# Macaron trunk with an mLSTM mixer: gate columns and the last norm's weights loaded behind x, and the first weight granules worked between the pieces of x

### What is the reference?

```python
h = h + 0.5 * swiglu_ffn(h, ffn_norm[0, 0], ffn_w_in[0, 0], ffn_w_out[0, 0])
u = rmsnorm(h, mix_norm[0])
h = h + mlstm_mixer(u, a_w_in[0], a_b_if[0], a_head_norm[0], a_w_out[0])   # gates: last 16 columns of a_w_in
h = h + 0.5 * swiglu_ffn(h, ffn_norm[0, 1], ffn_w_in[0, 1], ffn_w_out[0, 1])
return rmsnorm(h, final_norm)

def swiglu_ffn(x, g, w_in, w_out):
    a, b = jnp.split(rmsnorm(x, g) @ w_in, 2, axis=-1)
    return (jax.nn.silu(a) * b) @ w_out
```

### What does the change do?

GpSimd waits until the last piece of x has landed before it issues the gate columns and the bias. It issues the load of `final_gain` after it has kept the first residual sum (behind the first feed-forward part). ScalarE and VectorE take granule 0 right behind the first half of piece 0, granule 1 behind its second half, and granules 2 and 3 likewise with piece 1. TensorE multiplies granule 0 before it transposes piece 1, and granule 1 before piece 2.

```diff
@@ gpsimd
+            pool.wait_ge(x_landed[ND - 1], 16)
             for n in range(2 * KD // GKT):
                 k0, col = n // 2 * GKT, 2 * (NQ + NV) * COLS + n % 2 * HEADS
                 pool.dma_start(gw[:, n * F_AT:(n + 1) * F_AT].rearrange("p (k h) -> p k h", h=HEADS),
...
-            pool.dma_start(final_gain[:, :], final_norm.partition_broadcast(P))\
-                .then_inc(final_gain_landed, 16)
...
             for n in range(ND):
                 keep(R_H1 + n, n)
 
+            pool.dma_start(final_gain[:, :], final_norm.partition_broadcast(P))\
+                .then_inc(final_gain_landed, 16)
@@ tensor
             turn_x(0)
             pe.wait_ge(gains_ready, 1)
+            run(C_FFN[0], G_FFN[0], 0, 0, 1, GD, u_hi, u_lo, need=R_X)
             turn_x(1)
-            run(C_FFN[0], G_FFN[0], 0, 0, 1, GD, u_hi, u_lo, need=R_X)
+            run(C_FFN[0], G_FFN[0], 0, 1, 2, GD, u_hi, u_lo, need=R_X)
             turn_x(2)
-            run(C_FFN[0], G_FFN[0], 0, 1, 2, GD, u_hi, u_lo, need=R_X)
             turn_x(3)
             run(C_FFN[0], G_FFN[0], 0, 2, 6, GD, u_hi, u_lo, need=R_X)
@@ scalar
             for n in range(ND):
                 for half in range(2):
                     high_h(n, n, half, GAIN_FFN[0], aux[(2 * n + half) % len(aux)])
-                if n < 2:
-                    split(0, 2 * n, 2 * n + 2)
+                    if n < 2:
+                        split(0, 2 * n + half, 2 * n + half + 1)
```

### What does the profiler show before the change?

How to read it: one execution, slowest core, us unless ns; L and a number is a source line. 1 busy time by engine, 2 the same in 40 slices (tenths; PEclk the granted TensorE clock), 3 DMA queues, 4 the chain that set the end, 5 groups by cost and what they waited for, 6 DMA issues and landing times.

```text
span 1881.6 us, 24030 instructions
## 1 busy us (share of the span) xinstructions
PE 1861.5 (99%) x8408; PEld 1540.0 (82%) x8408; DVE 976.1 (52%) x1132; ACT 867.7 (46%) x972; POOL 36.5 (2%) x52
## 2 busy tenths in 40 slices
PE   7999999999999999999999999999999999999998
PEld 6888888888888888888888888888888888888886
DVE  5544444544545554555477655444455454544444
ACT  6444444444434443444445445444444444434443
POOL 2000000000000000000000000000000000000000
PEclk9999999999999999999999999999999999999999
DMA  7655555655555555556644456555555555555553
GB/s 238 199 192 189 190 190 189 189 186 191 183 195 190 189 185 195 162 179 191 190 142 150 159 187 190 194 189 188 189 189 188 190 189 187 191 192 191 195 195 135
DMA packets 180563, 350.06 MB, mean 186 GB/s; under 512 B 10848, under 2 KB 11040, under 8 KB 180256
## 3 DMA queue, kind: packets, MB, share of 16 engines
q1 hardware_dynamic: 179952, 348.17, 56.9%
q0 software_dynamic: 432, 1.18, 0.2%
q10 hardware_dynamic: 128, 0.03, 0.0%
HBM read 347.24 MB, written 2.10 MB: 186 GB/s over the span
## 4 chain that ended last, share of the span: by engine, by line
PE 99%; DMA 1%; SPq 0%; DVE 0%; ACT 0%; issue 0%
PE acc L337 95%; PE aux L366 2%; DMA h<-in_x_dram 1%; PE aux L524 1%; PE aux L475 0%; PE aux L512 0%; PE aux L510 0%; PE aux L526 0%; SPq L224 0%; PE aux L514 0%; ACT h L829 0%; SPq L234 0%; ACT scratch L615 0%; DVE tile L1176 0%; DVE newton L889 0%
## 5 line engine op out<-in xcount | busy, mean ns | idle before, releaser
L848 DVE TENSOR_TENSOR w_lo<-raw,w_hi 128x1024 fp32r<-128x1024 f32 x656 | 800.6, 1225 | 740.5 <-ACT w_hi L575 733.4
L575 ACT ACTIVATE w_hi<-raw 128x1024 fp32r<-128x1024 f32 x656 | 690.9, 1059 | 710.1 <-PE acc L337 709.6
L337 PE MATMUL acc<-w_hi,u_hi 128*128 128x512 f32 x1792 | 705.6, 394 | 0.0
L337 PE MATMUL acc<-w_hi,u_lo 128*128 128x512 f32 x1792 | 698.7, 390 | 0.0
L337 PE MATMUL acc<-w_lo,u_hi 128*128 128x512 f32 x1792 | 697.9, 389 | 0.0
L337 PEld LDWEIGHTS acc<-w_hi,u_lo 128*128 128x128 f32 x1792 | 336.5, 188 | 71.3
L337 PEld LDWEIGHTS acc<-w_lo,u_hi 128*128 128x128 f32 x1792 | 337.0, 188 | 68.0
L337 PEld LDWEIGHTS acc<-w_hi,u_hi 128*128 128x128 f32 x1792 | 336.8, 188 | 67.4
L337 PE MATMUL acc<-w_hi,g_hi 128*128 128x512 f32 x704 | 274.9, 390 | 0.0
L337 PE MATMUL acc<-w_hi,g_lo 128*128 128x512 f32 x704 | 274.0, 389 | 0.0
L337 PE MATMUL acc<-w_lo,g_hi 128*128 128x512 f32 x704 | 273.9, 389 | 0.0
(11 more groups left out here) (121 smaller groups left out, 502.4 us busy)
## 6 DMA issues: line engine op xcount, KB each, us to landing
raw<-in_ffn_w_in_dram SPq DMA_DIRECT2D x352, 512.0 KB, 3.5
raw<-in_ffn_w_out_dram SPq DMA_DIRECT2D x176, 512.0 KB, 3.6
raw<-in_a_w_in_dram SPq DMA_DIRECT2D x96, 512.0 KB, 3.9
raw<-in_a_w_out_dram SPq DMA_DIRECT2D x32, 512.0 KB, 4.1
h<-in_x_dram SPq DMA_DIRECT2D x4, 512.0 KB, 11.5
final_gain<-in_final_norm_dram POOLq DMA_DIRECT2D x1, 1024.0 KB, 8.6
out_dram<-h SPq DMA_DIRECT2D x1, 1024.0 KB, 3.9
out_dram<-h SPq DMA_DIRECT2D x2, 512.0 KB, 3.1
```

The source lines that it names most:

```text
L337: mm = nc.tensor.matmul(acc[:, TT * (c % 2) + t, :], s[:, k, tok], w[:, ring, kk, :], start=(k == 0 and n == 0), stop=(k == GK * granules ...
L575: nc.scalar.activation(w_hi[:, n % RING], raw[:, n % RING], ACT.Copy)\
L848: nc.vector.tensor_tensor(w_lo[:, n % RING], raw[:, n % RING], w_hi[:, n % RING].bitcast(F32), ALU.subtract)\
```

### What were the times without the change?

| | |
|---|---|
| time, median of 3 runs | 1883.54 us (1883.53 to 1883.62) |
| span of the profiled execution | 1881.6 us |
| TensorE matmul busy | 1861.5 us, 99% of the span |
| VectorE / ScalarE / GpSimd busy | 52% / 46% / 2% |
| chain that ended last | TensorE 99%, DMA 1% (`h<-in_x_dram`) |
| waits of TensorE for `h<-in_x_dram`, first 60 us | 7.8 us in 3 waits, longest 3.6 |
| load of `final_gain` | 1024 KB, issued at 10.32 us, 8.6 us to landing |
| loads of the gate columns | 8 of 16 KB, issued from 3.60 us on over 6.16 us, median 6.0 us to landing |
| loads of x | 4 of 512 KB, 4.6 / 11.5 / 15.2 us (least, median, most) to landing |
| ScalarE's copy of the gate columns (`gw_hi`) | at 36.03 us |

### Faster or slower?

Run time stayed within half a per cent, down by 0.2%.

| | before | after |
|---|---|---|
| time, median of 13 runs each | 1883.66 us (1883.52 to 1885.42) | 1879.90 us (1879.32 to 1880.62) |
| ratio of after to before | | 0.998, 95% interval 0.9973 to 0.9987 |
| span of the profiled execution | 1881.6 us | 1877.5 us |
| TensorE matmul busy | 1861.5 us | 1861.2 us |
| start of granule 2, from where TensorE has no gap | 23.46 us | 19.40 us |

The medians differ by 3.76 us. TensorE does the same work in the same busy time; what fell is its idle time at the start.

The account below looks back on a forecast made before the run. TensorE was taken to bound the kernel, gapless once granule 2 starts; that start moves from 23.46 to 19.9 us, so 1883.5 less 3.5 gives 1880.0 us, with nothing given back; range 1879.2 to 1881.4.

Parts of the forecast that it names:

- the start of granule 0 ahead of piece 1: Kernel start: with pieces 2 and 3 landed before TensorE asks, TensorE's order sets granule 2's start, 3.5 us sooner.
- Granule 0's start: TensorE at kernel start: after ScalarE's rounding and VectorE's part, granule 0 starts at about 10.0 us instead of 12.6.
- Its length: Granule 0's matmuls on TensorE: 3.9 us before, taken as 4.5 with no transposes just ahead, ending at 14.5.
- The rest up to granule 2: TensorE behind granule 0: piece 1's transposes 0.9 us, then piece 2, granule 1 and piece 3 4.5; granule 2 at 19.9.
- The gate columns' effect on the loads: Start-up loads: without gate columns piece 2 lands perhaps another 1.3 us sooner (4.5 us at 277 instead of 393 GB/s).
- nothing is given back: Later loads: gate columns land by about 28 us, needed after 30; final_gain's later load meets a stream with DMA to spare.
- the strongest way to a slower end: Late gate columns keep ScalarE waiting: 8 us of TensorE idle less 3.5 gained, 1888 us; slower got 0.04.
- the slow first matmuls decide the range: TensorE in granule 0: how long the first matmuls stay slow decides most of the range 1879.2 to 1881.4 us.

### Why was the prediction right, and which of its terms was off?

The prediction was that TensorE has no gap once granule 2 (the third block of weights, 12 matmuls to a block) has started, that the change is worth what it brings that start forward, 3.5 us, and that the time would be 1880.0 us. It is 1879.90, and 3.76 us below the time before. That the two times agree to 0.1 us is in part luck. In the profiled execution granule 2 starts 4.06 us sooner and not 3.5, and this execution took 1879.61 us; the others lie between 1879.32 and 1880.62, so the median is that of runs in which less was gained.

**The main cause of the gain is that TensorE no longer waits for pieces 1 and 2 of x.** In the kernel before it waited 2.5 us for piece 2 of x (until 18.96 us) and could start granule 0 only behind piece 1, which came at 11.0; from TensorE's timeline before:

```profile
11.01 1.94 PE L366 MATMUL aux<-ident,h 128*128 128x128 f32 x8 [3.61 <-DMA h<-in_x_dram]
```

In the kernel after TensorE runs without a gap from granule 0's start at 9.74 us, and granule 2 starts at 19.40 instead of 23.46 us. Its idle time in the first 60 us falls from 11.3 to 7.5 us: the 2.5 us ahead of piece 2 are gone, and of the 3.6 us ahead of piece 1 there remain 2.4, in which it waits for granule 0's `w_lo`. The other 0.3 us of the 4.06 lie in the work itself: piece 1's transposes, now behind granule 0, take 0.8 us instead of 1.6, and granule 0 takes 0.5 us longer.

**What brings it is load placement and order, and they overlap.** Medians in us:

| | both loads beside x | gate columns only beside x | final_gain only beside x | neither beside x |
|---|---|---|---|---|
| old order | 1883.7 | 1881.5 | not run | 1880.25 |
| new order | 1881.4 | 1880.0 | 1880.0 | 1879.9 |

The two loads moved without the new order give 3.5 of the 3.8 us, and the new order without them 2.3: the parts do not add up. The prediction gave the start of granule 0 ahead of piece 1 as what sets the new start. That is the order that was run, but with both loads moved and TensorE's old order the kernel ends only 0.35 us later, less than either kernel's own runs spread. In the new order TensorE asks for pieces 2 and 3 later (17.7 us and behind), so either load may come back beside x without a new wait.

**Granule 0's start** was forecast at 10.0 us and is 9.74. **Its length** was taken as 4.5 us, with slow early matmuls, and is 4.4. **The rest up to granule 2** (transposes of three pieces and granule 1) was taken as 5.4 us and is 5.3. Granule 2 thus starts 0.5 us before the forecast.

**The gate columns' effect on the loads was the mis-sized term.** The prediction reckoned that piece 2 would land 1.3 us sooner without them (from 277 against 393 GB/s) and 2.7 us sooner without final_gain. Measured from issue to landing, piece 2 takes 14.5 us in the kernel before, 11.9 with final_gain moved and 9.6 with both moved; in the new order the same three are 14.6, 12.3 and 9.9. So moving final_gain takes off 2.6 and 2.3 us, near the forecast, and the wait of the gate columns 2.3 and 2.4, nearly twice the forecast. The stretch that the prediction took the rate from, 8 to 12.5 us, was too short: with the gate columns issued at once in the new order the stream still runs at 264 GB/s from 9 to 15 us, where the whole change has 391. By estimate 6 us at that rate are 1.9 us lost, and the gate columns' own 128 KB at 391 GB/s make it 2.3. Nor do the two terms stand each by itself: with the gate columns late, final_gain beside x delays piece 3 by 1.4 us and piece 2 not at all. The wrong term did not reach the time: with the whole change piece 3 landed by 15.7 us, about 3 us ahead of its transposes, and even with the gate columns issued at once TensorE never waited for it.

**That nothing is given back** holds. ScalarE copies the late gate columns at 32.8 us with no wait, so the strongest way to a slower end (gate columns so late that TensorE starves) did not come about; and the load of final_gain at 749 us lands in 4.6 us while TensorE stays busy throughout.

**That the slow first matmuls decide the range** holds too. With 31 added transposes that keep TensorE busy until granule 0, that granule took 2.85 instead of 4.37 us and the median fell from 1879.9 to 1878.1 us, with 7 runs within 0.5 us where 13 runs of the kernel after lie within 1.3.

### What carries over to other kernels?

At the start of a kernel, list what each early load delays and when its own reader needs it: here 1 MB that is read 1.7 ms later and 128 KB that are read behind 30 us stood among the 4 MB of x and first weights that TensorE was waiting for. Reordering compute and clearing the load stream are two ways to hide the same wait, so do not add their gains; once the wait is gone the second is worth next to nothing (0.35 us here). When a start-up wait is gone, look at what was hidden beneath it, here TensorE's slow first matmuls, worth another 1.8 us and most of the spread.

### What did the runs show of the hardware?

Idle time ahead of TensorE's first matmuls costs time behind them. In the kernel after the first matmuls of granule 0 start 0.43 us apart and the later ones 0.23, close to the ratio of the clock's two levels, 1.2 and 2.4 GHz; with added transposes that keep TensorE busy from 2.7 us on, they are 0.23 apart from the second one on. The granted clock in the windows view reads 1.00 in that stretch all the same; that the slow matmuls ran at the lower level is read from their spacing alone. The Trainium skill, "TensorE: Matmul & The Clock Gate", section "Part 1: The HAM clock gate", says that the slow state is the default and that activity releases it, at a moment that varies from run to run; the traces of two kernels fit this: matmuls first came 0.23 apart at about 14.7 us in the kernel before, and only at 15.75 with the move of final_gain alone, though granule 0 started at 12.6 us in both. From TensorE's timelines, the kernel before and then that one:

```profile
14.45 0.42 PE L337 MATMUL acc<-w_lo,u_hi 128*128 128x512 f32 x1
14.71 0.39 PE L337 MATMUL acc<-w_hi,u_lo 128*128 128x512 f32 x1
14.93 0.39 PE L337 MATMUL acc<-w_hi,u_hi 128*128 128x512 f32 x1
```

```profile
15.34 0.57 PE L337 MATMUL acc<-w_hi,u_hi 128*128 128x512 f32 x1
15.75 0.39 PE L337 MATMUL acc<-w_lo,u_hi 128*128 128x512 f32 x1
15.98 0.40 PE L337 MATMUL acc<-w_hi,u_lo 128*128 128x512 f32 x1
```

The spread of the times fits this, if that variation reaches the time only where no later wait takes it up; with one trace of each kernel it is not shown run by run. Where TensorE still waits for piece 2 or 3 behind granule 0, the runs lie close: within 0.3 us with the new order and both loads left early, and within 0.5 us for 30 of 33 runs of the kernel before (why the other three are 1.4 us or more above its median stays open). In the five kernels without such a wait and without added transposes they spread over 1.2 to 1.8 us.

Loads that move few bytes can hold up a stream that moves many. The eight gate loads carry 128 KB in all, yet in the new order the stream ran at 278 GB/s beside them between 8 and 12.5 us and at 395 without them, and x's last piece took 2.5 us longer to land (13.1 against 10.6), as long as the 1 MB of final_gain made it wait in the old order (15.2 against 12.7). The DMA view between 6 and 16 us shows where the time went: queue, packets, MB, and the time that the packets took as a share of the 16 engines' 10 us. First the new order with the gate columns issued at once, then the kernel after:

```profile
q1 hardware_dynamic: 1534, 2.96, 100.1%
q0 software_dynamic: 288, 0.13, 7.3%
```

```profile
q1 hardware_dynamic: 2023, 3.91, 104.4%
```

The 288 packets of the gate loads and the bias took 0.7 us of the 10. The larger part of the loss is in the stream's own packets on q1, which took 104 ns each instead of 83. The Trainium skill, "DMA: Bandwidth & Descriptors", section "Why small descriptors are slow (HBM only)", names a fixed cost for each packet. The trace does not show that cost as the reason: the gate packets' own time covers under a third of the 2.4 us that the missing 0.95 MB need at 391 GB/s by estimate, and why the stream's packets took longer stays open. That GpSimd issues a load is not enough for it: with `final_gain` issued on GpSimd beside x and the gate columns late, the stream ran at 396 GB/s between 8 and 12.5 us.
